# Index-score head sums issued eight at a time instead of four

**Profile.** How to read it: one execution, slowest core, us unless ns; L and a number is a source line. 1 busy time by engine, 2 the same in 40 slices (tenths; PEclk the granted TensorE clock), 3 DMA queues, 4 the chain that set the end, 5 groups by cost and what they waited for, 6 DMA issues and landing times.

```text
span 2720.6 us, 54454 instructions; the slowest of 8 cores (2714.1 to 2720.6 us)
## 1 busy us (share of the span) xinstructions
PE 2638.7 (97%) x18194; PEld 1379.5 (51%) x18194; DVE 1739.0 (64%) x3064; ACT 1146.5 (42%) x2042; POOL 167.3 (6%) x147
## 2 busy tenths in 40 slices
PE   5999999999999999999999999999999999999997
PEld 3554333333333448888888544444444444444443
DVE  4871476895877978888877423236764646565566
ACT  4871688777776127777788300012010101011012
POOL 1120000000000100000000101000100001010010
PEclk9999999999999999999999999999999999999998
DMA  8658257656566773434130999984665756656683
GB/s 219 203 166 151 60 102 123 123 111 115 114 104 105 161 148 80 82 64 88 33 94 12 160 171 158 169 156 70 89 90 78 93 78 81 90 78 90 81 113 135
DMA packets 343657, 301.97 MB, mean 111 GB/s; under 512 B 90976, under 2 KB 308064, under 8 KB 336096
## 3 DMA queue, kind: packets, MB, share of 16 engines
q0 software_dynamic: 213328, 147.43, 41.4%
q1 hardware_dynamic: 130064, 151.06, 19.8%
HBM read 383.49 MB, written 50.33 MB: 159 GB/s over the span
## 4 chain that ended last, share of the span: by engine, by line
PE 91%; issue 2%; DVE 2%; ACT 2%; DMA 2%; SPq 0%; DVEq 0%; ACTq 0%; POOL 0%; POOLq 0%
PE ps L108 20%; PE ps L904 19%; PE ps L692 16%; PE ps L949 11%; PE ps L807 5%; PE ps L793 4%; PE ps L775 4%; PE ps L689 3%; PE ps L613 3%; PE ps L711 3%; PE ps L729 2%; DMA arena<-w_ck 1%; PE ps L604 1%; ACT arena L1096 1%; DVE arena L1410 1%
## 5 line engine op out<-in xcount | busy, mean ns | idle before, releaser
L108 PE MATMUL ps<-arena 128*128 128x128 bf16 (+1 forms) x4032 | 584.7, 298 | 4.4 <-DVE arena L1437 1.9
L904 PE MATMUL ps<-arena 128*128 128x512 bf16 x2352 | 508.6, 379 | 0.0
L692 PE MATMUL ps<-arena 128*128 128x512 bf16 x2048 | 462.7, 379 | 2.2 <-ACT arena L1074 1.6
L1297 DVE TENSOR_SCALAR_CACHE_REDUCE arena<-arena 128x512 bf16<-128x512 f32 (+7 forms) x160 | 418.0, 2613 | 51.6 <-DMA arena<-arena 31.8
L108 PEld LDWEIGHTS ps<-arena 128*128 128x128 bf16 x4032 | 319.2, 98 | 240.3 <-issue 8.1
L1096 ACT ACTIVATE arena<-ps,arena 128x512 bf16<-128x512 f32 x576 | 360.9, 691 | 121.4 <-PE ps L711 121.4
L1128 ACT ACTIVATE arena<-ps 128x512 bf16<-128x512 f32 x576 | 338.4, 599 | 100.8 <-PE ps L793 74.3
L904 PEld LDWEIGHTS ps<-arena 128*128 128x128 bf16 x2352 | 230.1, 98 | 277.5
L692 PEld LDWEIGHTS ps<-arena 128*128 128x128 bf16 x2048 | 190.6, 98 | 246.6 <-issue 34.4
L949 PE MATMUL ps<-arena 128*128 128x512 bf16 x1408 | 305.0, 379 | 0.2 <-DVE arena L1528 0.2
L1410 DVE TENSOR_TENSOR arena<-arena 128x512 bf16<-128x512 bf16 x576 | 233.3, 420 | 62.7 <-ACT arena L1128 40.1
(11 more groups left out here) (162 smaller groups left out, 2186.6 us busy)
## 6 DMA issues: line engine op xcount, KB each, us to landing
arena<-w_in POOLq DMA_DIRECT2D x22, 2048.0 KB, 22.1
arena<-x_all SPq DMA_DIRECT2D x38, 1024.0 KB, 6.8
arena<-w_ff_gate POOLq DMA_DIRECT2D x22, 1024.0 KB, 10.1
arena<-w_ff_up POOLq DMA_DIRECT2D x22, 1024.0 KB, 10.2
arena<-w_ff_down POOLq DMA_DIRECT2D x20, 1024.0 KB, 9.3
g_s<-arena SPq DMA_DIRECT2D x64, 256.0 KB, 4.0
arena<-g_s SPq DMA_DIRECT2D x64, 256.0 KB, 9.2
v_s<-arena SPq DMA_DIRECT2D x32, 256.0 KB, 2.9
```

The source lines that it names most:

```text
L108: last = pe.matmul(out, lhsT=lhsT(kc), rhs=rhs(kc), start=kc == 0, stop=kc == n - 1)
L692: mm = pe.matmul(ps[6 + u % 2][:, :], lhsT=WF[u // 8 % 2][:, kc, c * 128:(c + 1) * 128], rhs=xnT[:, kc, th * 512:(th + 1) * 512], start=kc ...
L904: mm = pe.matmul(ps[bank_of(m, b)][:, :], lhsT=lhsT(kc), rhs=rhs(kc), start=first and kc == 0, stop=kc == 7, skip_group_check=True)
L1297: dve.tensor_scalar(out=Mtm[:, 0:nk], in0=sc[:, 0:nk], scalar1=mid[:, c], scalar2=0.0, op0=ALU.is_gt, op1=ALU.add, accum_out=cnt[:, cc]).t ...
```

**Timings so far.**

| what | value |
|---|---|
| median time of three runs | 2729.1 us |
| profiled execution: its own time / span of its slowest core | 2721.67 us / 2720.6 us |
| TensorE (PE) busy | 2638.7 us (97%) |
| VectorE (DVE) busy | 1739.0 us (64%) |
| ScalarE (ACT) busy | 1146.5 us (42%) |
| mean granted TensorE clock, core 7 | 0.995 of full speed |
| logits matmuls, L711 | 576, first 286.1 us, last 867.9 us |
| head sums, L729 | 576, first 290.0 us, last 871.7 us |
| fill matmuls of the Gelu units, L689 | 512 |
| other fill matmuls, L692 | 2048, first at 444.9 us |

**Computes.**

```python
logits = jnp.einsum("bthd,bsd->bths", qib, k_idx).astype(jnp.float32) * IDX_DIM ** -0.5
score = jnp.einsum("bth,bths->bts", wib.astype(jnp.float32) * IDX_HEADS ** -0.5, jax.nn.relu(logits))
score = jnp.where(adm[None], score, -jnp.inf)
_, sel = lax.top_k(score, k_sel)
```

**Modification.** The sums are no longer issued in each round but in every second one, eight in a row. Waiting, strip, start and stop follow the item's own number. The number of buffers, eight, stays, written as `len(Rs)`.

```diff
                 seg = segs_before(i) + sg
-                if n % 16 == 0 and seg >= 2:
+                if n % 16 == 4 and seg >= 2:
                     pe.wait_ge(a_sc, seg - 1)
-                for k in range(4):
-                    N = items_before(i) + n + k
+                if n % 8 != 4:
+                    continue
+                for m in range(n - 4, n + 4):
+                    N = items_before(i) + m
                     pe.wait_ge(a_R, N + 1)
-                    pe.matmul(ps[4 + seg % 2][32 * k:32 * k + 32, :], lhsT=Sm[i % 2][:, item(n + k)[2], :], rhs=Rs[N % 8],
-                              start=n % 16 == 0, stop=n % 16 == 12).then_inc(p_S, 1)
+                    pe.matmul(ps[4 + seg % 2][32 * (m % 4):32 * (m % 4) + 32, :], lhsT=Sm[i % 2][:, item(m)[2], :], rhs=Rs[N % len(Rs)],
+                              start=m % 16 < 4, stop=m % 16 >= 12).then_inc(p_S, 1)
...
-                if N >= 8:
-                    act.wait_ge(p_S, N - 7)
-                act.activation(out=Rs[N % 8], in_=ps[N % 4][:, :], func=AF.Relu, scale=absw[i % 2][:, item(n)[2]:item(n)[2] + 1]).then_inc(a_R, 1)
+                if N >= len(Rs):
+                    act.wait_ge(p_S, N - len(Rs) + 1)
+                act.activation(out=Rs[N % len(Rs)], in_=ps[N % 4][:, :], func=AF.Relu, scale=absw[i % 2][:, item(n)[2]:item(n)[2] + 1]).then_inc(a_R, 1)
```

**Estimate beforehand.** TensorE was taken to bound the scoring stage, with ScalarE nearly as full during Gelu units. Terms -8.6 + 2 + 5 + 2 came to about zero, leaning to a small gain: 2727 us, range 2719 to 2738.

**Outcome.** The kernel now needs 0.6% more time.

| | median, us | ratio to the kernel before | 95% interval |
|---|---|---|---|
| kernel before | 2731.63 | 1 | |
| sums eight at a time | 2751.63 | 1.006 | 1.0031 to 1.0089 |

What follows compares the result with a forecast made beforehand.

Steps and rivals of the forecast that it cites:

- The round with eight sums costs 0.53 us to the first sum, 0.34 us for four sums and 0.22 us for four more: Scoring stage: with the 0.53 us round without sums, this makes 1.62 us a pair, against 1.74 before.
- The first Relu of every second round must wait for a sum, 5 us in the Gelu rounds and 2 us elsewhere: Scoring stage, eight buffers: Relus delayed by the eight sums cost 0.3 us a Gelu pair, 5 us, and perhaps 2 elsewhere.
- 0.12 us less in each of 72 pairs, at most 8.6 us: Scoring stage: fewer switches between kinds of matmul shorten two rounds from 1.74 to 1.62 us, at most 8.6 us in all.
- Strongest way to be slower: late Relus hold TensorE in all pairs: Delayed Relus hold TensorE outside Gelu units too: 16 us plus 10 Gelu, up to 2745, likelier 2738 us; slower chance 0.23.

**Why the prediction was wrong.**

The forecast was 2727 us, within 2719 to 2738, as a small gain from fewer switches between kinds of matmul less a loss from late Relus. The kernel became 0.6% slower, with a median of 2751.63 us.

**The main cause.** Each of the eight sums has a wait of its own on the semaphore of the Relus, and on TensorE's queue these waits cost time even though they are satisfied. The queue stands, by my reading, at the last logits matmul, which needs the round's last Relu and comes right before the sums. From that Relu's end to the next fill it took at least 1.47 us with eight sums and 0.95 us with four, and where the queue had no lead the sums started 0.126 us apart, each behind its own wait instruction of 51 ns. Eight sums took 0.85 us on average where 0.55 us is enough. With one wait in place of the eight, and nothing else changed, all of them took 0.55 us on core 3, the scoring stage fell from 601.3 to 587.9 us (it was 585.4 before the change), and the ratio to the kernel before from 1.006 to 1.0011. With one wait also ahead of the four sums of the kernel before, its stage took 583.2 us: the loss by the change is then 4.7 us instead of 15.9, so the waits account for 11.2 of it.

**"The round with eight sums costs 0.53 us to the first sum, 0.34 us for four sums and 0.22 us for four more": this step failed.** It took the 0.34 us of four sums from a round of the kernel before in which the last Relu had ended 1.08 us before the sums (606.47 + 1.84 = 608.31 to 609.39), long enough for the queue to get ahead:

```profile
606.47 1.84 ACT L1096 ACTIVATE arena<-ps,arena 128x512 bf16<-128x512 f32 x3
```

It then added only what four more sums take with the queue ahead. That part was right: 0.55 us for eight, 0.22 more than 0.33. The queue's part was left out. The sign of it stood in the trace of before: among the Gelu units four sums that start at 347.36 took 0.53 us until the next fill, with the same matmuls, and on core 3 up to 0.66.

```profile
347.89 2.98 PE L689 MATMUL ps<-arena 128*128 128x512 bf16 x13
```

The round without sums makes it worse: it is 3.66 us long (610.89 to 614.55), about 0.3 us shorter than a round of before, while ScalarE's round is as long as ever, so the next logits and sums come closer behind the last Relu, 0.75 us (614.34 to 615.09) instead of 1.08. Behind the Gelu units the forecast came to a gain of some 4.5 us (54 pairs at 0.12, less 2), and that part of the stage grew by 9.7 us; with one wait in place of the eight it took 10.4 us less.

**"The first Relu of every second round must wait for a sum, 5 us in the Gelu rounds and 2 us elsewhere": held, roughly in size.** 64 Relus on one core waited for a sum. Twelve buffers instead of eight took 4.4 us off the stage with eight waits, and 8.1 us (587.9 to 579.8) with one wait, 4.4 of them among the Gelu units and 3.6 behind; 7 were forecast. Twelve buffers alone left the kernel at 1.0039, so this is the smaller cost.

**"0.12 us less in each of 72 pairs, at most 8.6 us": right for the sums, over-sized for the kernel.** With one wait in both kernels the sums took 48.0 us four at a time and 39.5 us eight at a time with twelve buffers, on core 3: 8.5 us less. The 0.12 us per switch is thus what the runs show too (0.33 us for four sums, 0.55 for eight, at a pitch of 0.22). The Trainium skill, page "TensorEngine Tiling (Array Packing)", section "Key Properties", states that changing the tiling mode drains TensorE; the 0.12 us at each change fits that. Of the 8.5 us only 3.4 reached the stage (583.2 to 579.8 us, medians of one execution each, whose cores lie 5 and 7 us apart), and the two kernels' times, 0.9986 and 0.9981 of the kernel before, can't be told apart. Part of the rest came back as waits: on core 3 TensorE waited 12.8 us for ScalarE in the stage, against 8.8 with four at a time.

**"Strongest way to be slower: late Relus hold TensorE in all pairs": the direction came true, by another mechanism.** TensorE's visible waits for ScalarE in the stage were 11.7 us in all on core 3 after the change, 5.0 more than before, and removing the Relus' wait recovered 4.4 us. The sum of this case was wrong as well: 16 us and 10 us on top of 2729 are 2755 us, not 2745, and the range ended at 2738, short of either. That the kernel came out near 2745 us is luck of this case, as its cost was another.

What stays open: that TensorE's queue stands at the last logits matmul until the Relu is done is read from the order of the instructions and from the 0.45 us between that Relu's end and the sums, not tested by itself. Outside the scoring stage the slowest core after the change also spent 8.3 us more than the same core before (1858.9 and 1850.6 us after the last sum's start), 5.1 of them in one wait of a feed-forward matmul for weight sums that VectorE makes; in the median of the eight cores it was 2.1 us more, other variants show such differences between cores too, and it was not followed.

**What to carry to other kernels.**

Wait once for the last of a batch, not before each member, when the batch is issued behind an instruction that has itself stood waiting: of the 15.9 us by which the stage grew, 13.4 went with seven waits less. Batching small matmuls saves a switch of 0.12 us, but it needs more buffers (twelve instead of eight took 8.1 us off here), and it brings rounds of unequal length against a partner engine whose rounds are equal; here no gain over four at a time with one wait was left that the times could show. When an estimate takes a duration from a row, look for the same group of instructions elsewhere in the trace where the wait ahead of it ended later; if it is longer there, the row hides a cost.

**What the runs showed of the hardware.**

A satisfied semaphore wait before a matmul is not free once the queue has no lead. Where the last Relu had ended 1.19 us or more before a group that stands between logits and fills, eight sums with eight waits took 0.55 us; where it had ended 0.45 us before, 1.03 to 1.28 us; with one wait 0.55 us in either case. Each wait is an instruction of 51 ns on TensorE's queue, and a pair of wait and sum took 0.126 us there; eight sums without waits of their own started within 0.24 us (core 3). The profile names no wait for this: the sums' row only becomes longer, and so does that of their weight loads (0.12 to 0.58 us). The Trainium skill, page "Perfetto Trace Analysis", section "Tensor Engine Instruction (MATMUL, LD_WEIGHTS)", puts a matmul's time in the wait queue outside the window that the profile reports; the trace agrees: one sum's matmul lasts 0.38 us with eight waits and with one, and the lost time shows only in the distance between starts.
